# One hybrid trunk layer on eight cores: first keys in plain fp32, decay logits in two column halves, another order of the split of h

## The edit

The first head's keys are no longer made in three passes: TensorE multiplies the raw weights and `h_full` in plain fp32, each block as soon as VectorE has made it. The first weight piece is therefore not split in the first turn; ScalarE casts piece 1 at that place, ahead of the norm's root, and pieces 2 and 3 after it has moved `k0` out of PSUM. VectorE makes all of h, then the copy of the last tokens, then all eight second parts; GpSimd makes none. `decay_rows` puts tokens 0 to 255 on partitions 0 to 15 and tokens 256 to 511 on partitions 64 to 79, two matmuls of 256 columns in place of one of 512; VectorE needs one copy more to bring the second half back. Its taps for the query now stand ahead of the wait for the exponential. The load of the weights' piece 0 for the next turn, which stood ahead of the gate tiles, now waits until `k0` is done.

```diff
+    def whole_block(self, pe, k, out, x):
+        if k == 0:
+            pe.wait_ge(self.raw_in[0], 16)
+        return pe.matmul(out, self.raw[:, k, :], x[:, k, :], start=(k == 0), stop=(k == self.pieces[0] - 1))
...
+        ROWS_OF = [(slice(OWN * half, OWN * half + ROWS), slice(TOK // 2 * half, TOK // 2 * half + TOK // 2)) for half in (0, 1)]
...
-            w.load(sp, 1, (0,))
             sp.wait_ge(summed, 1)
             gate_tile(0)
             gate_tile(1)
-            w.load(sp, 1, (1,))
+            w.load(sp, 1, (0, 1))
             sp.wait_ge(pe_decay.sem, pe_decay.after("rows"))
             sp.wait_ge(own_made, 1)
+            sp.wait_ge(low, KD)
...
-            w.low(pool, 0, (0,))
-            for k in BY_POOL:
-                pool.wait_ge(high, k + 1)
-                pool.tensor_tensor(h_lo[:, k, :], h_full[:, k, :], h_hi[:, k, :].bitcast(F32),
-                                   ALU.subtract).then_inc(low["pool"], 1)
             w.low(pool, 0, range(1, w.n))
...
-                w.high(act, 0, (2, 3))
                 act.wait_ge(dve_decay.sem, dve_decay.after("neg_abs"))
...
-            w.high(act, 0, (0,))
+            w.high(act, 0, (1,))
             act.wait_ge(biases_made, 2)
             act.wait_ge(summed, 1)
...
-            w.high(act, 0, (1,))
             first_keys(0)
+            w.high(act, 0, (2, 3))
             front(0)
...
-                    if f == 0 and name == "k0":
-                        by, mine = ("dve", BY_DVE) if k in BY_DVE else ("pool", BY_POOL)
-                        pe.wait_ge(low[by], mine.index(k) + 1)
+                    if (f, name) == (0, "k0"):
+                        pe.wait_ge(scaled, k + 1)
+                        pe.sem_inc(passed, 1)
+                        ins = w.whole_block(pe, k, ps[:, F0, :], h_full)
...
+                    if (f, name) == (0, "k1"):
+                        pe.wait_ge(low, k + 1)
                         pe.sem_inc(passed, 1)
...
             def decay_rows():
                 for k in range(KD):
-                    ins = pe.matmul(ps[0:ROWS, ROW, :], consts["w_ab"][:, k, :], h_full[:, k, :], start=(k == 0), stop=(k == KD - 1))
+                    for at, tokens in ROWS_OF:
+                        ins = pe.matmul(ps[at, ROW, 0:TOK // 2], consts["w_ab"][:, k, :], h_full[:, k, tokens], start=(k == 0), stop=(k == KD - 1))
...
-                dve.tensor_scalar(dx, ps[0:ROWS, ROW, :], consts["ab_sign"][:, 0:1], consts["dt_bias"][:, 0:1], ALU.mult,
+                (at, tokens), (late_at, late_tokens) = ROWS_OF
+                dve.tensor_copy(dax[:, late_tokens], ps[late_at, ROW, 0:TOK // 2]).then_inc(made, 1)
+                dve.tensor_scalar(dx[:, tokens], ps[at, ROW, 0:TOK // 2], consts["ab_sign"][:, 0:1], consts["dt_bias"][:, 0:1], ALU.mult,
+                                  ALU.add).then_inc(made, 1)
+                own("late_half")
+                dve.tensor_scalar(dx[:, late_tokens], dax[:, late_tokens], consts["ab_sign"][:, 0:1], consts["dt_bias"][:, 0:1], ALU.mult,
                                   ALU.add).then_inc(made, 1)
...
-                first.go(CONV - 1)
+                first.go(2 * (CONV - 1))
                 dve.wait_ge(act_decay.sem, act_decay.after("e"))
...
             for k in range(KD):
                 dve.scalar_tensor_tensor(out=h_full[:, k, :], in0=x_in[:, k, :], scalar=gain[:, k:k + 1],
                                          in1=rms, op0=ALU.mult, op1=ALU.mult).then_inc(scaled, 1)
-
-                for m in {2: (0,), 4: (2,), 6: (4,), 7: (6, 7)}.get(k, ()):
-                    dve.wait_ge(high, m + 1)
-                    dve.tensor_tensor(h_lo[:, m, :], h_full[:, m, :], h_hi[:, m, :].bitcast(F32),
-                                      ALU.subtract).then_inc(low["dve"], 1)
+            dve.wait_ge(scaled, KD)
             dve.tensor_copy(h_tail[:], h_full[:, :, FROM - BACK:TOK]).then_inc(own_made, 1)
+            for k in range(KD):
+                dve.wait_ge(high, k + 1)
+                dve.tensor_tensor(h_lo[:, k, :], h_full[:, k, :], h_hi[:, k, :].bitcast(F32), ALU.subtract).then_inc(low, 1)
             dve.wait_ge(consts_in, 16 * (len(to_load) - 1))
             first = Front(0)
-            first.go(CONV - 1)
             decays()
```

More of the change, by code:

```diff
@@ L71, in __init__ @@
         self.hi_made = Steps(sem("w_hi_made"), range(self.n))
-        self.lo_first = Steps(sem("w_lo_first"), range(self.n))
+        self.lo_first = Steps(sem("w_lo_first"), range(1, self.n))
+        self.whole_used = None
         self.lo_made = Steps(sem("w_lo_made"), range(self.n))
@@ L94, in low_at @@
     def low_at(self, m, i):
+        if i == 0 and m == 0:
+            return self.whole_used
         return (self.lo_made.sem, self.lo_made.after(m, i - 1)) if i else (self.lo_first.sem, self.lo_first.after(m))
@@ L285, in mixers @@
         own_made = sem("own_made")
-        BY_DVE, BY_POOL = (0, 2, 4, 6, 7), (1, 3, 5)
-        low = {"dve": sem("low_dve"), "pool": sem("low_pool")}
+        low = sem("low")
         resets_in = sem("resets_in")
@@ L326, in mixers @@
         w.used = used
+        w.whole_used = pe_front.sem, pe_front.after("k0", 0)
         GATES_F, GATES_AT = 1, PAIR[1]
@@ L371, in mixers @@
                             + (both([f"Xk{c}"]) if c else []) + both([f"Xv{c}"]) + (both([f"Q{c}"]) if c else [])])
-        dve_decay = Steps(sem("dve_decay"), ["x", "neg_abs", "e_plus_1", "neg_rate", "part", "rest", "corr", "log1p",
+        dve_decay = Steps(sem("dve_decay"), ["late_half", "early_x", "x", "neg_abs", "e_plus_1", "neg_rate", "part", "rest", "corr", "log1p",
                                              "softplus", "g", "gc", "last_minus", "gcb", "gcol"])
@@ L762, in _ @@
             w.hi_made.open(act)
+            act.sem_inc(w.hi_made.sem, 1)
             ln_and_exp()
@@ L865, in unit @@
                         small.arrived(pe, tile_at[("q" if name == "q0" else name) + f"_{f}"])
-                    if f == 0 and name == "k0":
-                        by, mine = ("dve", BY_DVE) if k in BY_DVE else ("pool", BY_POOL)
-                        pe.wait_ge(low[by], mine.index(k) + 1)
+                    if (f, name) == (0, "k0"):
+                        pe.wait_ge(scaled, k + 1)
+                        pe.sem_inc(passed, 1)
+                        ins = w.whole_block(pe, k, ps[:, F0, :], h_full)
+                        if k == KD - 1:
+                            ins.then_inc(pe_front.sem, 1)
+                        return
+                    if (f, name) == (0, "k1"):
+                        pe.wait_ge(low, k + 1)
                         pe.sem_inc(passed, 1)
```

## What the kernel has to compute

```python
h = rms_norm(x, norm_mix_w)                     # x: 512 x 1024
z = h @ w_in                                    # q, k, v of mixers A and B, decay, beta, gates
o_a = chunk_band_attention(qa, ka, va, ...)     # 8 heads of 64
o_b = gated_deltanet(qkv_b, a_b, beta_b, ...)   # 8 heads of 128, short conv, per-head decay
g = -exp(a_log) * softplus(a_b + dt_bias)       # inside gated_deltanet: 8 decay and 8 beta logits
mixed = gates[0] * (o_a @ w_proj_a) + gates[1] * (o_b @ w_proj_b)
x = x + mixed @ w_out
x = x + peer_ffn(rms_norm(x, norm_ffn_w), ...)  # top-k retrieval of expert rows
```

## The kernel as it stood

| | |
|---|---|
| median of 3 runs | 608.09 us (604.93 to 610.28) |
| profiled execution: its own time, its span | 603.46 us, 601.6 us |
| spans of the cores | 593.4 to 601.6 us |
| TensorE busy | 473.9 us, 79% of the span |
| VectorE, ScalarE, GpSimd busy | 342.5, 167.8, 213.1 us |

### One profiled run, no edit

The page is one execution under the profiler, slowest core; times in us unless marked ns, Lnnn a source line. Parts: engine busy times, 40 slices in busy tenths (PEclk is TensorE's granted clock), DMA queues, the critical chain, the costliest instruction groups (busy, mean ns, idle before and its releaser), DMA issues. The chain is left out here.

```text
span 601.6 us, 8857 instructions; the slowest of 8 cores (593.4 to 601.6 us)
## 1 busy us (share of the span) xinstructions
PE 473.9 (79%) x3320; PEld 285.1 (47%) x3320; DVE 342.5 (57%) x862; ACT 167.8 (28%) x309; POOL 213.1 (35%) x214
## 2 busy tenths in 40 slices
PE   3699999999999999999999999730655656546665
PEld 1356588778876887777776646410210100000011
DVE  3747577677758775754643311653786556533531
ACT  2434651555254525445222232202102000100000
POOL 0422525010505040010011100574887877777610
PEclk9799999999999999999999999975685555555558
DMA  8964693207210731099034399699999999999994
GB/s 243 284 225 135 175 292 118 71 1 218 104 67 9 213 101 66 0 303 304 3 141 141 132 287 327 193 297 320 303 318 328 333 322 322 326 320 328 337 313 150
DMA packets 34714, 127.40 MB, mean 212 GB/s; under 512 B 4440, under 2 KB 9304, under 8 KB 31216
## 3 DMA queue, kind: packets, MB, share of 16 engines
q0 software_dynamic: 18432, 67.12, 34.5%
q1 hardware_dynamic: 16240, 59.72, 31.6%
HBM read 126.54 MB, written 0.28 MB: 211 GB/s over the span
## 5 line engine op out<-in xcount | busy, mean ns | idle before, releaser
L1684 PE MATMUL ps<-out_w,pf_spread 128*64 128x512 f32 x160 | 68.2, 967 | 43.4 <-DMA out_w<-in_up,pf_index 27.8
L1885 DVE SCALAR_TENSOR_TENSOR pf_product<-query_rows,pf_h_rows 128x1024 f32<-128x1024 f32 x56 | 68.5, 1224 | 55.5 <-DMA query_rows<-in_down,pf_index 38.7
L53 PE MATMUL ps<-h_lo,w_hi 128*128 128x512 f32 x160 | 71.1, 444 | 4.9 <-issue 4.3
L1614 POOL DMA_INDIRECT query_rows<-in_down,pf_index x56 | 61.5, 1098 | 25.9 <-issue 16.8
L55 PE MATMUL ps<-h_hi,w_hi 128*128 128x512 f32 x160 | 63.8, 398 | 0.0
L54 PE MATMUL ps<-h_hi,w_lo 128*128 128x512 f32 x160 | 63.6, 398 | 0.0
L1684 PEld LDWEIGHTS ps<-out_w,pf_spread 128*64 128x64 f32 x160 | 12.7, 194 | 98.4 <-issue 52.5
L1684 PE MATMUL ps<-pf_up_rest,pf_spread 128*64 128x512 f32 x96 | 37.7, 885 | 21.0 <-DMA pf_up_rest<-in_up,pf_index 10.5
L505 POOL TENSOR_SCALAR late<-late,mb_gcol 128x128 f32<-128x128 f32 x32 | 22.9, 735 | 77.6 <-DMA late<-rows_dram 61.6
L1619 POOL DMA_INDIRECT out_w<-in_up,pf_index x39 | 44.0, 1128 | 14.1 <-issue 10.1
L1669 ACT ACTIVATE pf_gelu<-pf_dots 128x4 f32<-128x4 f32 x16 | 3.3, 205 | 144.2 <-DVE pf_product L1885 86.8
(11 more groups left out here) (287 smaller groups left out, 924.3 us busy)
## 6 DMA issues: line engine op xcount, KB each, us to landing
late<-in_w_small SPq DMA_DIRECT2D x14, 1024.0 KB, 8.8
late<-in_w_kv SPq DMA_DIRECT2D x24, 512.0 KB, 10.4
late<-in_w_proj SPq DMA_DIRECT2D x3, 2048.0 KB, 12.7
query_rows<-in_w_query_first SPq DMA_DIRECT2D x4, 1024.0 KB, 14.6
out_w<-in_w_out SPq DMA_DIRECT2D x2, 2048.0 KB, 12.9
late<-in_w_query SPq DMA_DIRECT2D x2, 2048.0 KB, 16.2
mb_x<-in_xT SPq DMA_DIRECT2D x4, 512.0 KB, 9.2
mb_squares<-in_w_small SPq DMA_DIRECT2D x2, 1024.0 KB, 15.6
```

The lines of the kernel that those rows point to most:

```text
L53: pe.matmul(out, w_hi, x_lo, start=first, stop=False)
L1614: pool.indirect_dma_start(down_slot(n), None, down_dram, rows(n)).then_inc(down_in[n % DOWN_RING], 16)
L1684: ins = pe.matmul(ps[halves[half], bank, part], x, weights[:, columns[half]][:, part], start=first, stop=last)
L1885: dve.scalar_tensor_tensor(out=product[:, n % 2, :], in0=down_slot(n), scalar=1.0, in1=h_rows[:], op0=ALU.mult, op1=ALU.mult, accum_out=do ...
```

## Timing with the edit

Faster: a run takes 1.2% less time than it did.

| | |
|---|---|
| median of the changed kernel, 5 runs | 600.83 us |
| median of the kernel before, 5 runs | 608.09 us |
| ratio to the kernel before | 0.9883, 95% interval 0.9853 to 0.9914 |
| profiled execution: its own time, its span | 600.63 us, 598.8 us |
| spans of the cores | 595.2 to 598.8 us |

A ratio of 0.9883 is 7.1 us less, between 5.2 and 8.9 us. The slowest core of the profiled execution is core 3 after and was core 2 before, and their inputs arrived at different times, so spans are compared over all eight cores.

The account below looks back on a forecast made before the run. The prediction took TensorE to bound the kernel. 3.5 us less from the decay logits and 1 us less from the first keys made 4.5 us, of which 4 were counted: 604.0 us, between 600.0 and 609.0.

Parts of the forecast that it names:

- the first step of the prediction: TensorE, hardly resting from 22.55 to about 360 us, bounds the kernel; start-up time saved arrives at the end nearly whole.
- The logits: `decay_rows`: two matmuls of 256 columns run side by side, taking half of 0.88 us; 3.5 us less in all.
- The keys: First head's keys in plain fp32: `k0` ends near 31.3 us in place of 32.3 us, 1 us less.
- the first block then starts near 21.5 us: Start of TensorE's first plain fp32 key block, with the norm's root starting about 1.1 us after 18.31 us.
- The clock: TensorE's clock stays low through `k0` and decay logits: 3.2 us later, 611.3 us; slower by over 1% had chance 0.08.
- its own sum of 4.5 us: Start-up saving on TensorE: 3.5 us from `decay_rows` and 1 us from `k0`; 4 us of it was counted.

## Looking back

### Why the prediction was right, and where its sum was off

The main cause of the outcome is that TensorE, which hardly rests in this kernel up to about 350 us, gets through its start-up about 4 us sooner, and that this arrives at the end one for one. From the end of the sums of squares to the first query matmul it took 21.2 us before and 17.3 us after (medians of the cores). When both kernels were timed again on one chip, the mean of the eight cores' spans fell by 4.3 us. Holding TensorE 6.9 us longer at the same place, by computing the decay logits twice, made that mean 7.0 us longer. That the gain would arrive whole was the first step of the prediction, and it held.

**The logits.** Forecast: two matmuls of 256 columns, one on partitions 0 to 15 and one on 64 to 79, run side by side and take half the time, 3.5 us less. Measured: from logits to query 6.97 us before and 3.56 us after, 3.4 us less. With this edit alone in the kernel before, the mean of the spans fell by 3.1 us and the ratio was 0.9962 (0.9930 to 0.9993). The Trainium skill, "TensorE: Matmul & The Clock Gate", Part 3 on packing small matmuls, says that matmuls which leave most of the array idle can be given tiles of it, the column tile by the partition at which the output starts, and then run concurrently. The trace agrees, with 32 instructions of 256 columns in 3.63 us where 16 of 512 took 7.04 us: as many columns in all, in half the time.

**The keys.** Forecast: the norm's root (ScalarE's logarithm and exponential) 1.1 us later because a weight cast stands ahead of it, then blocks of 1.76 us for 5.7 us at the lower clock level and of 0.88 us behind it, in all 1.0 us less. The net was 0.5 us less, so this term of the sum was mis-sized. Two of its parts came out a little better than forecast and one worse:
- The root came 0.8 us later, not 1.1 us (0.86 us after the end of the sums in the median core, before 0.10 us).
- The eight blocks took 9.54 us to the logits in the median core, where 9.8 us were forecast.
- The step that failed is "the first block then starts near 21.5 us". With the root at 19.4 us and the 1.46 us that lie between the logarithm and the first h, this left 0.65 us from the first h to the first key matmul; it came 1.71 us behind it. Of the 1.06 us missed, 0.2 us are that even an undisturbed first block of h and its hand-over take 0.86 us. The other 0.85 us are an overlap that the prediction left out. The cast of weight piece 1 not only delays the root; it lets GpSimd begin the piece's second part just ahead of h. VectorE's first block of h took 1615 ns in place of about 740 ns, as it started while GpSimd was working. With the cast moved behind those of h the first key matmul came 0.86 us after the start of h, and the query 2.6 us sooner than in the changed kernel, of which the root and this overlap explain 1.6 us. The mean of the spans was then 6.2 us under the kernel before, where the change itself gave 4.3 us.

The overlap was no new thing. In the kernel before GpSimd makes the second part of weight piece 0 at this place, and on three of the eight cores h began before it had ended. Further on GpSimd makes three of h's second parts there, and blocks of h that VectorE began meanwhile took up to 1767 ns:

```profile
L1437 DVE SCALAR_TENSOR_TENSOR h_full<-mb_x,mb_gain,mb_AT x8: 737/750/1767, 19.8 to 28.3; 128x512 f32<-128x512 f32 x8
```

For the overlap of VectorE and GpSimd, the Trainium skill, "SBUF — State Buffer", section "SBUF: two separate sides", says that a VectorE instruction with two SBUF inputs and a GpSimd instruction that reads SBUF share a port pair, that the first to start holds it for its whole length, and that the other waits. The making of h has two such inputs. The trace agrees: on the slowest core GpSimd ended at 19.27 us and the instruction of VectorE that began at 18.21 us ended 0.56 us later, at 19.83 us. The kernel before and the two made from it (logits in halves, logits twice) show the same with other amounts of overlap: on fifteen of their 24 cores h began 0.25 to 1.07 us before GpSimd ended, and its first blocks took longer by that time less 0.2 us; on the nine without overlap they took no longer. That the port is the cause was not tried by itself.

**The clock.** The prediction named one way for the time to rise, to 611.3 us: that TensorE stays at the lower of its two clock levels through keys and logits. It did not: on the slowest core the granted clock was 0.51 of full speed from 20 to 26 us and 1.00 from 26 to 30 us. It rose about 6 us after the keys began, where 5.7 us was assumed. In the rows stand the window, its length, the busy us of TensorE, its weight loads, VectorE, ScalarE and GpSimd with their instructions, then the granted clock, the DMA share and GB/s.

```profile
20.00:26.00 6.00, 6.00 (x8) 2.49 (x9) 5.97 (x10) 4.90 (x9) 0.00 (x0) 0.51 1.02 347
26.00:30.00 4.00, 4.00 (x12) 1.57 (x12) 3.75 (x7) 0.00 (x0) 0.00 (x0) 1.00 0.97 322
```

**The time.** Forecast 604.0 us, in a range of 600.0 to 609.0 us; measured 600.83 us, close to the lower end. The first comparison gave 7.1 us (5.2 to 8.9 us), which is more than 1% and so a case that was given a chance of 0.22; the second gave 4.2 us (2.4 to 5.9 us), 602.48 against 606.78 us, within the 1% that was given 0.70. The start-up accounts for 3.9 us by the traces, and the 4 us that the forecast counted fit this size, in part because it had cut its own sum of 4.5 us. The surplus of the first comparison is most likely scatter: the time is that of the slowest core, and in its four executions the slowest core stood 2.4 us over the mean of the cores, while in the second one it stood 5.1 us over it, as the kernel before did beside it. Which core is slowed in the last 200 us, and by what, was not followed. The keys alone, with the logits in one piece, moved the mean of the spans by 1.3 us (0.4), 0.8 us more than the start-up of one execution shows; that remainder stays open.

### What to carry to other kernels

Here one engine is busy almost without a gap for over 300 us, and a microsecond taken from its start was a microsecond at the end; doubling the same piece of work is a cheap way to measure that price. A matmul with 16 output partitions and 512 columns took half the time (3.56 in place of 6.97 us for eight blocks) when its columns were cut in two and the halves put on separate column groups, even though VectorE then had to bring the halves together. When an operation is moved ahead of a critical one, look also at what it releases: here a cast cost its own 0.8 us and 0.85 us more through the engine that it started. Moving it back has a price as well: the same two engines then met later, at the second parts of h, and TensorE lost about 0.6 us on five of the eight cores behind it.

And where the time is the slowest of eight cores, average the spans of all of them: their mean had a standard error of 0.1 to 0.5 us and told apart parts of 1.3 and 3.1 us that ratios of the slowest core could not.

### What the runs showed of the hardware

- VectorE's multiply of two SBUF operands, 128x512, took 1615 ns when it began during a GpSimd subtraction that also read SBUF, and 737 to 751 ns otherwise (slowest core of the changed kernel, and the same core with the cast late). It ended 0.54 to 0.56 us after GpSimd's instruction on all eight cores of the changed kernel, in both executions. With the cast late a VectorE subtraction of two SBUF operands took 2853 ns in place of 683 ns, and GpSimd's own instruction 2.71 us in place of 2.34 us.
- The time that TensorE needed to come to its full clock after the start of the keys was not the same on every core: the eight key blocks took 8.73 to 9.97 us on the eight cores of one execution, though VectorE made the blocks of h faster (one in 0.74 us) than TensorE used them. With the cast late, core 1 took 7.03 us for them: its clock had not fallen in the 2.4 us between the sums and the keys. The window 18 to 22 us of that core, where on core 3 of the same execution, after the same 2.4 us, the clock stood at 0.72 from 18 to 24 us:

```profile
18.00:22.00 4.00, 3.34 (x8) 1.62 (x9) 4.00 (x7) 3.19 (x6) 0.00 (x0) 1.00 1.05 338
```

- The granted clock of a window is not always to be trusted by itself: on core 5 of the changed kernel it reads 1.00 in every window from 20 to 30 us, yet the keys took 8.93 us, which is the pace of a core whose clock had fallen, not the 7.03 us above.
